# Differential heads: the two sets of weights are subtracted before they are turned and averaged

**Profiler page.** One profiled execution on the slowest core, in us unless ns is written; L12 is line 12 of the kernel. 1 busy time (PEld: TensorE's weight loads), 2 busy tenths in 40 slices (PEclk: granted clock), 3 DMA queues, 4 the chain that ended last, 5 costly groups with the idle time before them and its releaser, 6 DMA issues.

```text
span 2017.1 us, 26524 instructions
## 1 busy us (share of the span) xinstructions
PE 1999.0 (99%) x11118; PEld 1682.1 (83%) x11118; DVE 1339.8 (66%) x1485; ACT 968.0 (48%) x1152; POOL 47.3 (2%) x89
## 2 busy tenths in 40 slices
PE   8999999999999999999999999999999999999998
PEld 6889888888988887788888688888888888778887
DVE  5876666677566775676558775567855567667555
ACT  6555444655444543444445554444544444345443
POOL 0000000000000000000000000000000000000000
PEclk9999999999999999999999999999999999999999
DMA  8325655523666555446557455546565555455553
GB/s 254 121 69 178 198 175 176 173 95 107 199 196 201 174 196 187 159 137 205 191 188 203 138 182 190 186 152 229 182 197 185 182 188 188 155 172 170 193 186 104
DMA packets 239416, 351.17 MB, mean 174 GB/s; under 512 B 15937, under 2 KB 134081, under 8 KB 239298
## 3 DMA queue, kind: packets, MB, share of 16 engines
q1 hardware_dynamic: 238722, 348.75, 53.0%
q10 hardware_dynamic: 576, 0.73, 0.1%
HBM read 344.31 MB, written 1.05 MB: 171 GB/s over the span
## 4 chain that ended last, share of the span: by engine, by line
PE 95%; DVE 1%; ACT 1%; DMA 1%; issue 1%; SPq 0%; ACTq 0%; DVEq 0%
PE psD L2178 19%; PE psD L2191 15%; PE psD L2192 15%; PE psD L2196 13%; PE psD L2182 9%; PE psD L2160 3%; PE psD L2159 3%; PE psD L2164 2%; PE psD L2194 2%; PE psD L2504 1%; DMA raw<-in_w_in 1%; PE psD L2458 1%; PE psD L2574 1%; PE psD L2575 1%; PE psD L2818 1%; PE psD L2275 1%
## 5 line engine op out<-in xcount | busy, mean ns | idle before, releaser
L1197 DVE TENSOR_TENSOR wl<-raw,wh 128x2048 fp32r<-128x2048 f32 (+2 forms) x327 | 723.8, 2219 | 276.7 <-ACT wh L664 276.5
L664 ACT ACTIVATE wh<-raw 128x2048 fp32r<-128x2048 f32 (+2 forms) x327 | 605.5, 1855 | 315.2 <-PE psD L2194 254.4
L2178 PE MATMUL psD<-AHL,wh 128*128 128x512 f32 x1664 | 586.8, 397 | 0.0
L2182 PE MATMUL psD<-AHL,wl 128*128 128x256 f32 x1560 | 436.8, 280 | 0.0
L2178 PEld LDWEIGHTS psD<-AHL,wh 128*128 128x128 f32 x1664 | 312.5, 188 | 76.6
L2191 PE MATMUL psD<-wh,HH 128*128 128x512 f32 x880 | 350.8, 399 | 0.0
L2192 PE MATMUL psD<-wl,HH 128*128 128x512 f32 x880 | 348.5, 396 | 0.0
L2196 PE MATMUL psD<-wh,HL 128*128 128x512 f32 x748 | 296.1, 396 | 0.0
L2182 PEld LDWEIGHTS psD<-AHL,wl 128*128 128x128 f32 x1560 | 294.2, 189 | 1.5
L2191 PE MATMUL psD<-wh,AHL 128*128 128x512 f32 (+3 forms) x516 | 198.9, 386 | 2.3 <-DVE AHL L1233 1.5
L2191 PEld LDWEIGHTS psD<-wh,HH 128*128 128x128 f32 x880 | 165.7, 188 | 41.0 <-DVE AR L1933 1.5
(11 more groups left out here) (393 smaller groups left out, 2258.8 us busy)
## 6 DMA issues: line engine op xcount, KB each, us to landing
raw<-in_mlp_w SPq DMA_DIRECT2D x128, 1024.0 KB, 5.4
raw<-in_ret_w_in SPq DMA_DIRECT2D x48, 1024.0 KB, 5.2
raw<-in_w_gate SPq DMA_DIRECT2D x20, 1024.0 KB, 5.3
raw<-in_w_up SPq DMA_DIRECT2D x20, 1024.0 KB, 5.3
raw<-in_w_down SPq DMA_DIRECT2D x20, 1024.0 KB, 5.5
raw<-in_ret_w_out SPq DMA_DIRECT2D x16, 1024.0 KB, 5.0
raw<-in_w_in SPq DMA_DIRECT2D x15, 1024.0 KB, 5.1
raw<-in_cf_w_pw SPq DMA_DIRECT2D x12, 1024.0 KB, 5.6
```

The lines of the kernel that those rows point to most:

```text
L664: e.activation(wh[q % NHL][:, 0:kt * n], raw[q % NRAW][:, 0:kt * n], ACT.Copy).then_inc(*up("act_wh", q))
L1197: e.tensor_tensor(wl[q % NHL][:, 0:kt * n], raw[q % NRAW][:, 0:kt * n], wh[q % NHL][:, 0:kt * n].bitcast(F32), ALU.subtract).then_inc(*up( ...
L2178: e.matmul(o, hi[:, k, fs], both[:, k, :, :], start=k == 0, stop=False, skip_group_check=True)
L2182: e.matmul(o[:, S:2 * S], lo[:, k, fs], AH[:, k, :], start=False, stop=k == 7, skip_group_check=True)
```

**Old kernel.**

| what | value |
|---|---|
| time, median of 3 | 2019.59 us (2019.43 to 2019.62) |
| the profiled execution's own time | 2018.93 us |
| its span in the trace | 2017.1 us |
| PE busy | 1999.0 us (99%) |
| DVE busy | 1339.8 us (66%) |
| ACT busy | 968.0 us (48%) |
| chain that ended last, share of PE | 95% |

**Reference program.**

```python
def diff_mixer(q, k, v, lam_vecs, sub_g, lam_init, cos, sin):
    ...
    lam = jnp.exp(jnp.sum(lv[0] * lv[1])) - jnp.exp(jnp.sum(lv[2] * lv[3])) + lam_init
    ...
    def block(s0):
        ...
        s = jnp.einsum('bqhcd,bkhcd->bhcqk', qb, k) * scale
        p = masked_softmax(s, kpos[None, :] <= tq[:, None])
        a = p[:, :, 0] - lam * p[:, :, 1]
        return jnp.einsum('bhqk,bkhd->bqhd', a.astype(v.dtype), v)
    o = sweep_query_blocks(block, seq)
    o = rmsnorm(o, sub_g) * (1.0 - lam_init)
    return o.reshape(bsz, seq, GROUP_WIDTH)
```

**Change tried.** The second half's exponentials are multiplied by a coefficient (minus lambda, times the first half's sum, over the second half's sum) and added in place to the first half's, head by head, on VectorE ("less"). Only the result is turned and averaged, and the output is scaled by the first half's reciprocal. Unit d1 is then neither turned nor averaged, and unit d is turned and averaged once. The two buffers of turned weights rotate over the units that are still turned. The order of the steps of the mixers in the programs of TensorE, ScalarE and VectorE is changed from the first blocks to the last; the diff below shows it for the later part.

```diff
--- before.py
+++ after.py
...
             at_ = UNITS.index((u, t)) - n
             return UNITS[at_] if at_ >= 0 else None
 
+        TURNED = [u for u in UNITS if u != ("d1", 1)]
+
         def etile(u, t):
-            return ET[UNITS.index((u, t)) % 2]
+            return ET[TURNED.index((u, t)) % 2]
+
+        def turned_ago(u, t, n):
+
+            at_ = TURNED.index((u, t)) - n
+            return TURNED[at_] if at_ >= 0 else None
+
+        def turns(u, t):
+
+            return 2 if t or u == "k" else 1
 
         def last_turn(u, t):
-            return ("wt", u, t, 1 if t or u in JOINT else 0)
+            return ("wt", u, t, turns(u, t) - 1)
 
         def ebuf(u, t):
...
 
                 def turned(u, t):
                     et = etile(u, t)
-                    for kt in range(2 if t or u in JOINT else 1):
+                    for kt in range(turns(u, t)):
                         e.wait_ge(*at("pe_mix", l, "wt", u, t, kt))
-                        if kt == 0 and earlier(u, t, 2):
-                            e.wait_ge(*at("pe_mix", l, "av", *earlier(u, t, 2)))
+                        if kt == 0 and turned_ago(u, t, 2):
+                            e.wait_ge(*at("pe_mix", l, "av", *turned_ago(u, t, 2)))
                         e.activation(et[:, kt, :], bank(bank_of["wt", u, t, kt]), ACT.Copy).then_inc(*up("act_mix", l, "et", u, t, kt))
 
...
                 high_to(z(6, 1))
-                feature("bq", T_BQ, 32.0 ** -0.5)
-                compress_exp(1)
-                feature("bk", T_BK)
-                exps("k", 0)
-                z_out(5, 0)
                 turned("ks", 1)
                 turned("kw", 1)
                 exps("d0", 1)
+                group_high(2)
+                z_out(5, 0)
                 z_out(5, 1)
+                exps("d1", 1)
+                turned("k", 0)
                 high_to(o0)
-                group_high(2)
-                turned("k", 0)
                 compress_exp(0)
-                exps("d1", 1)
                 z_out(6, 0)
-                z_out(6, 1)
-                turned("d0", 1)
                 feature("dq", T_DQ, 0.125)
                 feature("dk", T_DK)
                 exps("d", 0)
-                turned("d1", 1)
+                turned("d0", 1)
+                z_out(6, 1)
                 high_to(o0 + 1)
-                group_high(0)
+                high_to(o0 + 2)
                 exps("dil", 1)
                 turned("d", 0)
-                high_to(o0 + 2)
+                group_high(0)
+                turned("dil", 1)
                 exps("dil", 0)
-                turned("dil", 1)
                 turned("dil", 0)
+                high_to(o0 + 3)
                 group_high(1)
-                high_to(o0 + 3)
                 group_high(3)
...
                 def lambda_end():
                     le = st(2, "le")
                     e.wait_ge(*at("act_mix", l, "le"))
-                    e.scalar_tensor_tensor(tri, le[:, 0:1], lam_init, le[:, 1:2], ALU.add, ALU.subtract).then_inc(*sig("lam"))
+                    e.scalar_tensor_tensor(tri, le[:, 1:2], lam_init, le[:, 0:1], ALU.subtract, ALU.subtract).then_inc(*sig("lam"))
 
                 def gates_start():
                     ipf = Z[:, :, C_CI:C_CI + 8]
...
                     e.reciprocal(rz, z).then_inc(*sig("rz", u, t))
                     e.wait_ge(*got("rz", u, t))
                     if u == "d1":
-                        e.tensor_scalar(cf, rz, tri, None, ALU.mult).then_inc(*sig("cf", u, t))
+                        e0, e1 = ebuf("d0", t), ebuf("d1", t)
+                        e.scalar_tensor_tensor(cf, rz, tri, st(4, "z", "d0", t), ALU.mult, ALU.mult).then_inc(*sig("cf", u, t))
+                        e.wait_ge(*got("cf", u, t))
+                        for h in range(H):
+                            e.scalar_tensor_tensor(e0[:, h, :], e1[:, h, :], cf[:, h:h + 1], e0[:, h, :], ALU.mult, ALU.add).then_inc(*sig("less", t, h))
                     elif u in ("ks", "kw"):
                         gi = 0 if u == "ks" else 1
                         e.tensor_tensor(in_order(cf), in_order(rz), by_pair(gate[:, t, 4 * gi + 4:4 * gi + 8]), ALU.mult).then_inc(*sig("cf", u, t))
...
                         three = lambda a: a.rearrange("p (i u j) -> p i u j", i=2, u=2)
                         e.tensor_tensor(three(cf), three(rz), gate[:, t, 4:12].rearrange("p (u j i) -> p i u j", u=2, j=2), ALU.mult).then_inc(*sig("cf", u, t))
                     elif u == "d":
-                        second = rz.rearrange("p (i u j) -> p u i j", i=2, u=2)[:, 1]
-                        e.tensor_scalar(second, second, tri, None, ALU.mult).then_inc(*sig("cf", u, t))
+                        e_ = ebuf(u, t)
+                        second = lambda a: a.rearrange("p (i u j) -> p u i j", i=2, u=2)[:, 1]
+                        e.scalar_tensor_tensor(second(cf), second(rz), tri, z.rearrange("p (i u j) -> p u i j", i=2, u=2)[:, 0], ALU.mult, ALU.mult).then_inc(*sig("cf", u, t))
+                        e.wait_ge(*got("cf", u, t))
+                        for h in range(H):
+                            k = (h // 2) * 4 + h % 2
+                            e.scalar_tensor_tensor(e_[:, k, :], e_[:, k + 2, :], cf[:, k + 2:k + 3], e_[:, k, :], ALU.mult, ALU.add).then_inc(*sig("less", t, h))
 
                 def out(u, t):
                     e.wait_ge(*at("pe_mix", l, "av", u, t))
                     e.wait_ge(*own("dve"))
-                    if u in ("ks", "d0", "dil"):
+                    if u == "d":
+                        first_rz = st(8, "rz", u, t).rearrange("p (i u j) -> p u i j", i=2, u=2)[:, 0]
+                        e.tensor_tensor(opair(t, 1), averages_of(u, t), bc(first_rz, 3, 64), ALU.mult).then_inc(*sig("out", u, t))
+                    elif u in ("ks", "d0", "dil"):
                         g = {"ks": 0, "d0": 1, "dil": 3}[u]
                         e.tensor_tensor(opair(t, g), averages_of(u, t), spread_heads(st(4, "cf" if u == "ks" else "rz", u, t)), ALU.mult).then_inc(*sig("out", u, t))
                     elif u in JOINT:
                         t8 = TM.rearrange("p (k d) -> p k d", k=8)
                         two = TM.rearrange("p (i u j d) -> p u i j d", i=2, u=2, j=2)
                         av = bank(bank_of["av", u, t]).rearrange("p (k d) -> p k d", k=8)
-                        e.tensor_tensor(t8, av, bc(st(8, "cf" if u == "k" else "rz", u, t), 2, 64), ALU.mult).then_inc(*sig("op", u, t))
+                        e.tensor_tensor(t8, av, bc(st(8, "cf", u, t), 2, 64), ALU.mult).then_inc(*sig("op", u, t))
                         e.wait_ge(*got("op", u, t))
-                        if u == "d":
-                            e.tensor_tensor(opair(t, 1), two[:, 0], two[:, 1], ALU.subtract).then_inc(*sig("out", u, t))
-                        else:
-                            e.tensor_tensor(opair(t, 0), two[:, 0], two[:, 1], ALU.add).then_inc(*sig("out", u, t))
+                        e.tensor_tensor(opair(t, 0), two[:, 0], two[:, 1], ALU.add).then_inc(*sig("out", u, t))
                     else:
                         t4 = TM[:, 0:S].rearrange("p (i j d) -> p i j d", i=2, j=2)
                         e.tensor_tensor(t4, averages_of(u, t), spread_heads(st(4, "cf", u, t)), ALU.mult).then_inc(*sig("op", u, t))
                         e.wait_ge(*got("op", u, t))
-                        g, op = (1, ALU.subtract) if u == "d1" else (0, ALU.add)
-                        e.tensor_tensor(opair(t, g), opair(t, g), t4, op).then_inc(*sig("out", u, t))
+                        e.tensor_tensor(opair(t, 0), opair(t, 0), t4, ALU.add).then_inc(*sig("out", u, t))
...
                 memory_out(0)
-                compress_soft(1)
+                compress_weights(1)
+                low_to(z(6, 0))
                 head_norm(0, 2)
-                low_to(z(6, 0))
-                soft("k", 0)
-                compress_weights(1)
+                weights("kw", 1)
                 memory_out(1)
-                low_to(z(6, 1))
-                weights("kw", 1)
+                weights("k", 0)
                 head_norm(1, 2)
-                weights("k", 0)
                 head_scale(0, 2)
                 soft("d0", 1)
+                compress_turned(1)
                 head_scale(1, 2)
-                compress_turned(1)
                 out_gate(0)
                 out_gate(1)
+                low_to(z(6, 1))
                 compress_soft(0)
+                soft("d1", 1)
+                group_low(2)
                 weights("d0", 1)
+                rope("d", 5, heads(C_DQ, 8, 64), 64, K_C64, K_S64, K_N64)
                 out("ks", 1)
-                out("kw", 1)
-                soft("d1", 1)
-                low_to(o0)
-                group_low(2)
-                rope("d", 5, heads(C_DQ, 8, 64), 64, K_C64, K_S64, K_N64)
                 soft("d", 0)
                 compress_weights(0)
+                weights("d1", 1)
+                out("kw", 1)
```

(174 more changed lines are left out.)

**Forecast.** The prediction took TensorE to bound the kernel in the mixers: 2019.6 us less 5.2 us of removed transposes and averaging matmuls gives 2014.4, and with small waits allowed the forecast was 2014.8 us, range 2012.4 to 2018.6.

**After the run.** About level: a run takes 0.33% less time than it did.

The changed kernel takes 2012.83 us (median of 6, 2011.27 to 2015.22) against 2019.61 us (median of 6, 2018.64 to 2021.97) for the kernel before: 6.8 us less, a ratio of 0.9967 with a 95% interval of 0.9957 to 0.9977. It is faster by more than 0.2%.

What follows compares the result with a forecast made beforehand.

Steps and rivals of the forecast that it cites:

- TensorE bounds the mixers, so work taken off it comes off the end, unless it then waits: In the mixers, 120 to 135 us, TensorE is busy 14.92 of 15.00 us, so removed work shortens the run unless its queue waits.
- Twelve transposes at 0.11 us are 1.32 us a layer: On TensorE, units d1 and d need 12 fewer transposes per layer, at 0.11 us each, saving 1.32 us.
- Twelve averaging matmuls at 0.108 us are 1.30 us a layer, 2.6 us a layer for both kinds: On TensorE, 12 fewer averaging matmuls save 1.30 us per layer; with the transposes 2.6 us, or 5.2 in two layers.
- VectorE has room, with 2.8 us a layer added and 1.5 taken away: Per layer, eight fused multiply-adds add 2.8 us to VectorE and about 1.5 go; its 4.7 idle us in 15 suffice.
- The chain of the first half's turn just fits, with a wait of a few tenths allowed: Before d0's turn, about 11 us of matrix work covers about 10.5 of VectorE work; a few tenths of waiting per layer allowed.
- The rest of the new order neither saves nor costs much: In the mixers, the remaining reordering of steps should neither save nor cost much, since hardly any idle time is left.

**Why the prediction was right, and which of its steps were off.**

The main cause of the measured outcome is the work that left TensorE: 12 transposes and 12 averaging matmuls in each of two layers. With that work issued again by repeating it, everything else of the change kept, the kernel took 2019.35 us, a ratio of 0.9999 (0.9990 to 1.0009) to the kernel before; the gain of 6.8 us is gone.

The times per layer below run from one fixed matmul behind a layer's mixers (a mark) to the same matmul of the next layer.

- *TensorE bounds the mixers, so work taken off it comes off the end, unless it then waits.* This held. From mark to mark the time fell by 3.86 us, and no wait of TensorE is listed in the second layer's mixers, before or after.
- *Twelve transposes at 0.11 us are 1.32 us a layer.* This held. With all the removed work issued again a layer grew by 4.00 us; 12 averaging matmuls at their measured 0.223 us (next step) are 2.68 of it, which leaves 1.32 us for 12 transposes.
- *Twelve averaging matmuls at 0.108 us are 1.30 us a layer, 2.6 us a layer for both kinds.* This term was half of what it is. A float32 averaging matmul stands in the trace as two records of 0.108 us, and the prediction took a row of fourteen records as fourteen matmuls of the program. The trace of before had it: the one signalling matmul of each unit, 20 in the program, has 40 records. With 36 more of these matmuls a layer the layer grew by 8.04 us, 0.223 us each. So the term is 2.6 to 2.7 us, the sum 3.9 to 4.0 a layer and 7.8 to 8.0 in all, which puts the sum at about 2011.8 instead of 2014.4. The trace shows 7.42 us at the end of the second layer's mixers; the medians show 6.8, with an interval of 4.6 to 8.7.
- The Trainium skill, in "FP8 and Floating Point Precision", section "TensorE Precision Notes", says that true FP32 takes four passes through the array. The trace shows two records for such a matmul; how many passes are in a record, no run here shows.
- *VectorE has room, with 2.8 us a layer added and 1.5 taken away.* This held: the additions are 0.42 and 0.285 us each, and VectorE's busy time rose by 2.3 us in both layers together.
- *The chain of the first half's turn just fits, with a wait of a few tenths allowed.* It fits: the additions end 0.9 us before the transposes that need them, and there is no wait.
- *The rest of the new order neither saves nor costs much.* In the sum this held: with TensorE's work repeated and the new order kept, the kernel took the time of before (2019.35 us). But the order is not free to choose. The subtraction in the old order of steps took 2017.77 us, only 1.9 under before: TensorE waited 1.4 us in each layer for a PSUM bank that VectorE had not yet read, and at the end of the second layer's mixers that kernel was 2.8 us behind the changed one; where the rest of the 4.9 us between their medians went is not shown. And the old computation in the new order, in one placing of the second half's steps, took 2028.8 us, 9 us more than before, also with waits for banks. The prediction had no term for this: a step put in or taken out moves the banks of all that follow.

The prediction's time of 2014.8 us was 2.0 us too high: the averaging term was short by 2.6 us in all, while it allowed some waits that did not come and the medians show about 1 us less than the removed work. That the time lies inside the range of 2012.4 to 2018.6 is partly luck: the sum with the right price, 2011.8, lies below it. The missing 1 us is within the spread of the runs and is left open. It may be lost behind the mixers, where the change touches nothing: the profiled executions took 1146.15 us there for the kernel before and 1149.86 for the changed one.

**What to carry to other kernels.**

Count an operation's price from a whole unit whose number of operations in the program is known, not from one row's count: here a line that the program runs 20 times had 40 records. Where one engine's queue is full, algebra that moves work from it to an engine with idle time can pay the full price of the work removed, if the queue then does not wait: here the subtraction with its new order gave 6.8 us, and in the old order 1.9 us, with an interval that reaches zero. After taking steps out of a queue, look at who reads the buffers that rotate, since a wait for a bank shows at a step that the change did not touch.

**What the hardware showed that was not expected.**

A 64-column float32 averaging matmul took as long per record (0.108 us) as a 128-column transpose (0.109 us), and needed two records, so 0.217 us in the queue for half the columns. Repeated 36 times more a layer, it cost 0.223 us each, measured by the marks.
